# A split-precision transformer kernel on one core: attention 1 interleaved with pool projection and output slabs, first slabs in pieces, layer norms by column half

## The diff under test

The parts are these.

- First slabs: `x` and the first two weight slabs are loaded, split and multiplied in five pieces of 1, 1, 2, 2 and 2 blocks of 128 input rows. Slab 2 is split in two halves. ScalarE issues the first three loads of `x`; GpSimd's small loads wait for the third piece.
- Attention 1: the first tile of the pool projection is done half ahead of the first scores and half behind them, the probabilities are turned inside the pool part, and the output slabs stand between single values, scores and turns. The scores of groups 1 to 3 use one pair of PSUM banks, group 0 the other.
- Layer norms 0 and 1: the second tile's last products are done by column half, each half's sum and statistics are taken as it ends, and its turns stand inside the first tile's up projection. The up projection of the second tile goes by halves of its input rows.
- The last norm: the second tile's products, sums, squares and final product go by column half, and its last scaling is shared by VectorE and ScalarE.

The diff, cut to its core:

```diff
+        PIECES = [range(0, 1), range(1, 2), range(2, 4), range(4, 6), range(6, 8)]
+        piece_loaded = [sem(f"piece_loaded{i}") for i in range(len(PIECES))]
...
-        def scores_of(g):
-
-            pair = acc[:, 2 * (g % 2):2 * (g % 2) + 2, :].rearrange("p b (i n) -> p (b i) n", i=2)
+        def scores_of(g, a=None):
+
+            at = 2 * (min(g, 1) if a is att1 else g % 2)
+            pair = acc[:, at:at + 2, :].rearrange("p b (i n) -> p (b i) n", i=2)
...
+        def x_piece(ks, x=None):
+            return (hlf if x is None else x)[:, ks[0] // 4, ks[0] % 4 * SEQ:(ks[-1] % 4 + 1) * SEQ]
+
+        def x_part(i, ks):
+            return xt[:, i, ks[0]:ks[-1] + 1, :].rearrange("p k n -> p (k n)")
+
+        def w_piece(w, ks):
+            return w[:, ks[0] // 4, ks[0] % 4 * N:(ks[-1] % 4 + 1) * N]
+
+        def slab_half(w, m, half):
+            return w[:, m, half * D:(half + 1) * D]
...
-            for m in range(RAW):
-                if m < 2:
-
-                    sp.dma_start(hlf[:, m, :], dr["x_turned"][:, m, :]).then_inc(x_loaded[m], 16)
-                load(m)
-            for m in range(RAW, SLABS):
+            for i, ks in enumerate(PIECES):
+                if i >= 3:
+                    sp.dma_start(x_piece(ks), x_piece(ks, dr["x_turned"])).then_inc(piece_loaded[i], 16)
+                sp.dma_start(w_piece(raw, ks), dr["slabs"][ks[0] // 4][:, ks[0] % 4 * N:(ks[-1] % 4 + 1) * N])\
+                  .then_inc(piece_loaded[i], 16)
+            for m in range(2, SLABS):
...
+            pq.wait_ge(piece_loaded[2], 32)
...
+            for i, ks in enumerate(PIECES[0:3]):
+                act.dma_start(x_piece(ks), x_piece(ks, dr["x_turned"])).then_inc(piece_loaded[i], 16)
+            for i, ks in enumerate(PIECES):
+                act.wait_ge(piece_loaded[i], 32)
+                nc.scalar.activation(x_part(0, ks), x_piece(ks), ACT.Copy).then_inc(x_hi, 1)
+                nc.scalar.activation(w_piece(whi, ks), w_piece(raw, ks), ACT.Copy)\
+                  .then_inc(hi_done if ks[-1] % 4 == 3 else piece_hi, 1)
+            act.wait_ge(raw_loaded[2], 16)
+            for b in range(2):
+                nc.scalar.activation(slab_half(whi, 2, b), slab_half(raw, 2, b), ACT.Copy)\
+                  .then_inc(hi_done if b == 1 else piece_hi, 1)
+            splits.next = 3
...
-            for t in range(TT):
-                square(n7, t)
+            square(n7, 0)
+
+            act.wait_ge(n7.sq_ready, n7.tiles + 1)
+            for j, to, done in ((0, VAR + 1, first_sum), (1, SQ + 1, n7.sq_ready)):
+                act.wait_ge(n7.sum_ready, n7.groups + j + 3)
+                nc.scalar.activation(reg[:, JUNK + j * N:JUNK + (j + 1) * N], h[:, 1, j * N:(j + 1) * N], ACT.Square,
+                                     scale=D ** -0.5, accum_out=st[:, to:to + 1]).then_inc(done, 1)
+            act.wait_ge(product_ready, 1)
+            act.wait_ge(n7.rstd_ready, n7.tiles + 2)
+            x = xn_tile(1)[:, N:D]
+            nc.scalar.activation(x, x, ACT.Copy, scale=st[:, RSTD + 1:RSTD + 2]).then_inc(xn_ready_act, 1)
...
-            def layer(l, n, src, t, v):
-
-
-                acc_done(dve, src, 2 if src is w_out else 1, t == 1)
-                for j in range(2):
-                    step(nc.vector.scalar_tensor_tensor(half(t, j), half(t, j), ALPHA, acc[:, 2 * t + j, :],
-                                                        ALU.mult, ALU.add))
-                for j in range(2):
-                    step(nc.vector.bn_stats(st[:, BN + 6 * j:BN + 6 * j + 6], half(t, j)))
+            def layer_sum(src, t, j):
+
+                acc_done(dve, src, (2 if src is w_out else 1) + t, (t, j) == (1, 1))
+                step(nc.vector.scalar_tensor_tensor(half(t, j), half(t, j), ALPHA, acc[:, 2 * t + j, :],
+                                                    ALU.mult, ALU.add))
+                step(nc.vector.bn_stats(st[:, BN + 6 * j:BN + 6 * j + 6], half(t, j)))
+
+            def layer_stats(l, t):
+
                 nc.vector.bn_aggr(st[:, MV + 2 * t:MV + 2 * t + 2],
                                   st[:, BN:BN + 12].rearrange("p (c s) -> p c s", s=6)).then_inc(l.var_ready, 1)
+
+            def layer_rest(l, n, t, v):
+
                 dve.wait_ge(l.var_ready, t + 1)
                 vec_wait(v)
                 vec_wait(v + 1)
@@ -815,6 +870,17 @@
                         ins = nc.vector.scalar_tensor_tensor(to[:, k, :], src[:, k, :], st[:, at:at + 1],
                                                              hi[:, k, :], ALU.mult, ALU.subtract)
                 ins.then_inc(n.xt_ready, 1)
+
+            def layer_tile1(l, n, src, v):
+
+                layer_sum(src, 1, 0)
+                xt_lo(n, 0)
+                xt_lo(n, 1)
+                layer_sum(src, 1, 1)
+                layer_stats(l, 1)
+                layer_rest(l, n, 1, v)
+                xt_lo(n, 2)
+                xt_lo(n, 3)
...
+                if a is att1:
+                    maxima(0)
+                    splits.upto(end + 2)
+                    evacuate(w_in, len(IN_UNITS) - 2, IN_UNITS[-2])
+                    maxima(1)
+                    splits.upto(end + 3)
+                    between()
+                    splits.upto(end + 4)
+                    maxima(2)
+                    scaled(0)
+                    scaled(1)
+                    splits.upto(end + 5)
+                    turned(0)
+                    maxima(3)
+                    splits.upto(end + RING)
+                    scaled(2)
+                    scaled(3)
+                    filler()
+                    turned(1)
+                    return
                 maxima(0)
                 maxima(1)
                 splits.upto(end + 1)
                 between()
-                if a is att1:
-                    splits.upto(end + 2)
-                    maxima(2)
                 scaled(0)
                 scaled(1)
-                if a is att2:
-                    maxima(2)
+                maxima(2)
...
-            for j in range(2):
-                k = slice(4 * j, 4 * j + 4)
-                dve.wait_ge(x_hi, j + 1)
-                nc.vector.tensor_tensor(xt[:, 1, k, :].rearrange("p k n -> p (k n)"), hlf[:, j, :],
-                                        xt[:, 0, k, :].rearrange("p k n -> p (k n)"), ALU.subtract)\
-                  .then_inc(x_lo, 1)
-                splits.upto(j + 1)
+            parts = 0
+            for i, ks in enumerate(PIECES):
+                dve.wait_ge(x_hi, i + 1)
+                nc.vector.tensor_tensor(x_part(1, ks), x_piece(ks), x_part(0, ks), ALU.subtract).then_inc(x_lo, 1)
+                if ks[-1] % 4 == 3:
+                    dve.wait_ge(hi_done, ks[-1] // 4 + 1)
+                else:
+                    parts += 1
+                    dve.wait_ge(piece_hi, parts)
+                nc.vector.tensor_tensor(w_piece(wlo, ks), w_piece(raw, ks), w_piece(whi, ks), ALU.subtract)\
+                  .then_inc(lo_done if ks[-1] % 4 == 3 else piece_lo, 1)
+            for b in range(2):
+                if b == 0:
+                    dve.wait_ge(piece_hi, parts + 1)
+                else:
+                    dve.wait_ge(hi_done, 3)
+                nc.vector.tensor_tensor(slab_half(wlo, 2, b), slab_half(raw, 2, b), slab_half(whi, 2, b),
+                                        ALU.subtract).then_inc(lo_done if b == 1 else piece_lo, 1)
+            splits.next = 3
             step(nc.vector.memset(reg[0:HEADS, ONES:ONES + SEQ], 1.0))
-            dve.wait_ge(small_loaded, 7 * 16)
-            for n, u in enumerate(IN_UNITS[:-1]):
...
+            def first_sums():
+                dve.wait_ge(h_loaded, 16 * TT)
                 for j in range(2):
-                    xt_lo(n0, 2 * t + j)
+                    layer_sum(w_out, 0, j)
+                layer_stats(l0, 0)
+
+            attention(att1, DH1, WIDTH // P, WIDTH // P, w_in.end, mask_diagonal, pooled, first_sums)
+            layer_rest(l0, n0, 0, 0)
+            layer_tile1(l0, n0, w_out, 0)
             fused(mlp, f_mlp, None, squared_unit)
 
 
-            for t in range(TT):
-                layer(l1, n1, mlp, t, 2)
-                for j in range(2):
-                    xt_lo(n1, 2 * t + j)
+            for j in range(2):
+                layer_sum(mlp, 0, j)
+            layer_stats(l1, 0)
+            layer_rest(l1, n1, 0, 2)
+            layer_tile1(l1, n1, mlp, 2)
...
-            for t in range(TT):
-                for j in range(2):
-                    add_acc(n7, ffd, 2 * t + j, 0.5, 1, t == 1)
-                rms(n7, t, 11)
+            for j in range(2):
+                add_acc(n7, ffd, j, 0.5, 1, False)
+            rms(n7, 0, 11)
+
+            for j in range(2):
+                add_acc(n7, ffd, 2 + j, 0.5, 2, j == 1)
+                dve.wait_ge(n7.sum_ready, n7.groups + 3 + j)
+                if j == 0:
```

(188 more changed lines are left out.)

58 lines of the change are left out of this document (17 added, 41 removed).

## The computation

```python
def hybrid_mixer(x, w_in, b_f, pool_w, pool_scale, w_out):
    h = x @ w_in
    ...                       # h is cut into u, q, k, v and f_logit
    pool_out = pool_mixer(u, pool_w, pool_scale)
    attn_out = forgetting_attention(q, k, v, f_logit)
    return jnp.concatenate([pool_out, attn_out], axis=-1) @ w_out

def first_block(x, w_in, b_f, pool_w, pool_scale, w_out, ln1_g, ln1_b, w_mlp1, w_mlp2, ln2_g, ln2_b):
    for l in range(DEPTH):
        mix = hybrid_mixer(x, w_in[l], b_f[l], pool_w[l], pool_scale[l], w_out[l])
        x = layer_norm(ALPHA * x + mix, ln1_g[l], ln1_b[l])
        hid = jnp.square(jax.nn.relu(x @ w_mlp1[l]))
        x = layer_norm(ALPHA * x + hid @ w_mlp2[l], ln2_g[l], ln2_b[l])
    return x

def rmsnorm(x, g):
    xf = x.astype(jnp.float32)
    y = xf * lax.rsqrt(jnp.mean(xf * xf, axis=-1, keepdims=True) + EPS)
    return (y * g.astype(jnp.float32)).astype(x.dtype)

def second_block(...):
    ...
        h = h + 0.5 * swiglu(rmsnorm(h, norm_g[i, 2]), ffn_w_in[i, 1], ffn_w_out[i, 1])
    return rmsnorm(h, final_g)
```

## The kernel as it stood

| what | before |
|---|---|
| time, median of 3 | 1413.46 us |
| profiled execution, own time | 1411.4 us |
| profiled execution, span | 1409.7 us |
| TensorE busy (matmul) | 1378.2 us, 98% |
| VectorE busy | 964.9 us, 68% |
| ScalarE busy | 676.7 us, 48% |
| chain of work that ended last | PE 93%, DVE 3%, ACT 1%, DMA 1%, issue 1% |
| mean granted TensorE clock | 0.989 |

### Its profile

One profiled execution on the slowest core, in us unless ns is written; L12 is line 12 of the kernel. 1 busy time (PEld: TensorE's weight loads), 2 busy tenths in 40 slices (PEclk: granted clock), 3 DMA queues, 4 the chain that ended last, 5 costly groups with the idle time before them and its releaser, 6 DMA issues.

```text
span 1409.7 us, 18656 instructions
## 1 busy us (share of the span) xinstructions
PE 1378.2 (98%) x7514; PEld 1188.4 (84%) x7514; DVE 964.9 (68%) x1174; ACT 676.7 (48%) x824; POOL 49.2 (3%) x76
## 2 busy tenths in 40 slices
PE   6999999999999999999999999999999999999997
PEld 5878888888888889988888888888888888888886
DVE  5546766567766677877766667666667987686664
ACT  5432444445544454446544554554553544564442
POOL 1001000002000010001000000000000000000000
PEclk9889999999999999999999999999999999999999
DMA  8512845545555545245554536445384554365540
GB/s 323 220 57 96 296 179 181 199 158 189 200 193 203 201 170 217 93 149 194 216 202 179 191 118 257 182 179 184 136 305 166 204 209 187 131 226 201 202 149 30
DMA packets 37732, 259.91 MB, mean 184 GB/s; under 512 B 4344, under 2 KB 4384, under 8 KB 7696
## 3 DMA queue, kind: packets, MB, share of 16 engines
q1 hardware_dynamic: 34272, 245.38, 47.2%
q0 software_dynamic: 3376, 13.34, 2.6%
HBM read 257.65 MB, written 2.63 MB: 185 GB/s over the span
## 4 chain that ended last, share of the span: by engine, by line
PE 93%; DVE 3%; ACT 1%; issue 1%; DMA 1%; POOL 0%; DVEq 0%; POOLq 0%; SPq 0%; ACTq 0%
PE mm L1379 14%; PE tp L1379 14%; PE acc L1234 10%; PE acc L1236 9%; PE acc L1235 9%; PE mm L1386 7%; PE tp L1386 7%; PE mm L1234 5%; PE mm L1235 5%; PE mm L1236 5%; PE acc L1691 1%; PE acc L1333 1%; PE mm L1587 1%; PE mm L1405 1%; DVE wlo L742 1%
## 5 line engine op out<-in xcount | busy, mean ns | idle before, releaser
L742 DVE TENSOR_TENSOR wlo<-raw,whi 128x2048 fp32r<-128x2048 f32 x232 | 529.1, 2289 | 54.5 <-ACT whi L486 54.3
L486 ACT ACTIVATE whi<-raw 128x2048 fp32r<-128x2048 f32 x232 | 441.8, 1909 | 39.5 <-DMA raw<-slabs_dram 29.9
L1379 PE MATMUL mm<-xt,whi 128*128 128x512 f32 x896 | 234.7, 393 | 1.0 <-DVE xt L815 1.0
L1379 PE MATMUL tp<-xt,whi 128*128 128x512 f32 x896 | 234.0, 392 | 0.0
L1234 PE MATMUL acc<-whi,ht 128*128 128x512 f32 x576 | 226.9, 394 | 0.7 <-DVE ht L859 0.7
L1236 PE MATMUL acc<-whi,ht 128*128 128x512 f32 x576 | 224.4, 390 | 0.0
L1235 PE MATMUL acc<-wlo,ht 128*128 128x512 f32 x576 | 224.2, 389 | 0.0
L1379 PEld LDWEIGHTS mm<-xt,whi 128*128 128x128 f32 x896 | 160.3, 189 | 29.2 <-DVE xt L815 1.4
L1379 PEld LDWEIGHTS tp<-xt,whi 128*128 128x128 f32 x896 | 160.6, 189 | 27.6
L559 ACT ACTIVATE ht<-hid 128x256 fp32r<-128x256 f32 (+1 forms) x116 | 54.4, 469 | 168.3 <-DVE hid L909 124.2
L1386 PEld LDWEIGHTS tp<-xt,wlo 128*128 128x128 f32 x896 | 123.0, 190 | 9.3
(11 more groups left out here) (186 smaller groups left out, 1553.3 us busy)
## 6 DMA issues: line engine op xcount, KB each, us to landing
raw<-slabs_dram SPq DMA_DIRECT2D x232, 1024.0 KB, 4.9
vec<-vectors_dram POOLq DMA_DIRECT2D x12, 512.0 KB, 5.6
tables_dram<-table_dram POOLq DMA_DIRECT2D x1, 1536.0 KB, 9.5
hlf<-x_turned_dram SPq DMA_DIRECT2D x2, 512.0 KB, 6.9
h<-x_dram POOLq DMA_DIRECT2D x2, 512.0 KB, 4.1
htf<-tables_dram POOLq DMA_DIRECT2D x1, 1024.0 KB, 6.3
htf<-vectors_dram POOLq DMA_DIRECT2D x1, 1024.0 KB, 8.8
h<-bands_dram POOLq DMA_DIRECT2D x1, 768.0 KB, 8.4
```

The lines of the kernel that those rows point to most:

```text
L486: nc.scalar.activation(whi[:, m % RING, :], raw[:, m % RAW, :], ACT.Copy).then_inc(hi_done, 1)
L742: nc.vector.tensor_tensor(wlo[:, m % RING, :], raw[:, m % RAW, :], whi[:, m % RING, :], ALU.subtract).then_inc(lo_done, 1)
L1379: ins = nc.tensor.matmul(halves_of(out), w[0], xt[:, :, k, :], start=k == 0, stop=k == KD - 1)
```

## Measured

Faster: a run takes 1.2% less time than it did.

The changed kernel takes 1396.76 us, the median of 5 runs (1392.34 to 1397.45), against 1413.79 us in 5 runs of the kernel before (1412.99 to 1414.15). The ratio is 0.9878, with a 95% interval of 0.9867 to 0.989: 17 us, 1.2% faster. The forecast was 1394 us, with a range of 1386 to 1403.

A forecast was written before the change was run, and what follows sets the result against it. The prediction took TensorE, 98% busy, to bound the kernel, losing time by standing, half clock and the last norm. Start 6, attention 6, norms 6.5 and end 1.5 summed to 20 us: 1394 us, range 1386 to 1403.

The forecast's parts named there:

- The start, forecast at 6 us: First slabs: first matmul near 7 us instead of 13.36, later pieces keep up, no later wait before attention; 6 us gained.
- Attention, forecast at 6 us: Attention 1: of 25 us at 1.2 GHz, about half returns to full clock through full products between scores and turns; 6 us.
- The norms, forecast at 6.5 us: Layer norms 0 and 1: waits of 1.6 and 4.1 us and a clock fall costing 1.5 us nearly all hidden; 6.5 us.
- The end, forecast at 1.5 us: Behind the last matmul: only half a tile left, so half the last two products and of the sum before goes; 1.5 us.
- The strongest way to the other side: Attention: VectorE and ScalarE release TensorE, gaps lengthen half-clock stretches beyond the start's gain; about 1418 us; slower by over 0.2%: 0.03.

The follow-up runs named there:

- the first four experiments: Kernel before with start by pieces (0.9972), that with slabs 3 to 8 half loaded (1409.76 us), kernel before with norms changed (0.9966), changed kernel with whole first slabs (0.9918).

## Looking back

### Why the prediction was right in sum and wrong in two of its terms

The main cause of the 17 us is that TensorE, with the same 7514 matmuls, starts sooner, stands less and runs less at half clock, and that less work is left behind its last matmul. In the profiled executions, 14.7 us apart, attention 1 with its output slabs gave 5.4 us, the two layer norms 5.65, the start 3.1 and the end 0.5. All four of the forecast's terms (6, 6.5, 6 and 1.5 us, 20 in all) came out too large. The measured 17 us lies nearer to the 20 than the 14.7 of the profiles does because the profiled executions are a shorter one of the kernel before and a longer one of the changed kernel; that part of the agreement is luck. Put into the old kernel alone, the start gave 4.0 us (2.5 to 5.2), the norms 4.8 (3.3 to 6.4) and the attention 3.3 (1.8 to 4.5). Attention, norms and end together, with whole first slabs, gave 11.6 (9.5 to 13.7), about 3 more than the 4.8, 3.3 and 0.5 of these parts.

**The start, forecast at 6 us, kept 3.1: this term was mis-sized.** The forecast held that TensorE had no later wait before attention and that later pieces would keep up. The first matmul did come 7.1 us sooner (6.23 us). But the old kernel had no waits there because it started late. The lead was down to 5.4 us at the 13th matmul, which begins the third piece: TensorE waited 0.5 us for it, and ScalarE had waited 2.5 us for its load. Behind it TensorE waited 0.3 us for VectorE's evacuation of the first unit and, near 26 us, 1.1 us for the fifth slab, and 3.1 us of the lead were left at the first scores. With the start alone the first scores came only 1.5 us sooner, behind four waits of 3.0 us together. Where slabs 3 to 8 were loaded by half, with the same work on the engines, the wait of 1.5 us near 32 us went and the scores came 2.1 us sooner again. So the supply of slabs takes most of what an early start wins here. The rest is VectorE: with half loads its evacuation still held TensorE for 0.5 us and its split of the fifth slab for 0.4. Put back to whole first slabs, the changed kernel took 1400.78 us, 4.0 us more, so 3 to 4 us is what the start is worth.

The DMA engines moved 402 GB/s from 7 to 14 us in the changed kernel, and 372 from 30 to 50 us, where the kernel before had 393 and 335; their busy share from 7 to 50 us was 0.95 and 0.89. The Trainium skill, "DMA: Bandwidth & Descriptors", section Bandwidth, gives a core about 358 GB/s when both cores that share the device memory load, and a measured 425 GB/s for one core whose neighbour is idle. This kernel uses one core, and its windows lie between the two.

**Attention, forecast at 6 us from the clock alone, gave 5.4, but near half of it was not the clock: the number was close by luck.** The forecast held that half of some 25 us at half clock would go back to full clock. Half-clock time between 50 and 130 us fell from 23.9 to 17.0 us, by 6.9 and not by 12. Four kernels with the old order of attention give the price of it, from their first scores to the first up projection behind norm 0:

| kernel | at half clock, us | stretch, us |
|---|---|---|
| norms changed alone | 20.5 | 69.6 |
| before | 23.9 | 71.05 |
| start changed alone | 23.9 | 71.0 |
| start alone, half loads | 30.7 | 74.2 |

The slope is (74.2 - 69.6) / (30.7 - 20.5) = 0.45 us for each us at half clock, close to the half that the forecast took. So 6.9 us less are worth 3.1 of the 5.4 us. The other 2.3 roughly match the waits of 0.9, 1.0 and 0.8 us that TensorE had there and that the sum left out.

The code of attention is the same in all four, so 20.5 to 30.7 us is how far the half-clock time goes without a change of the order. The four kernels with the new order had 17.0 (the changed kernel), 17.1 (with whole first slabs), 13.6 (with VectorE's order at the end moved) and 17.2 us (the attention alone, up to its wait for norm 0). The two groups do not overlap, and the attention alone ran at a mean clock of 0.989 to 0.993 in ten runs where the kernel before had 0.987 to 0.990 in thirteen. So the new order does hold the clock better, but with one profile of each kernel the 3.1 us are a rough figure.

The order of attention alone did not bring it all: with the norms as before, TensorE stood 1.9 us for norm 0 and the clock fell to 0.67 behind that, and the stretch was only 1.9 us shorter. With the norms changed too and whole first slabs it was 5.4 shorter. The forecast priced the parts as if they were apart; these two are worth more together.

**The norms, forecast at 6.5 us, gave 5.65: right.** The waits of 4.1 and 1.6 us behind norms 1 and 0 became 0.4 and 0.2, and the clock stayed at 1.00 behind norm 1 where it had been 0.60. That fall was forecast to cost 1.5 us. In the old kernel with the early start and half loads the clock stayed at 1.00 behind the same wait of 3.0 us, and the projection there was 1.6 us shorter than with whole loads, where it fell. With the norms changed alone the stretch behind norm 1 took the same 16.76 us as in the whole change, instead of 21.90. Not foreseen were 1.3 us given back in the next layers (0.5 in the MLP, 0.8 behind norm 1), where the first down projections waited 0.3 and 0.6 us for their inputs, which they had not done before.

**The end, forecast at 1.5 us, gave 0.5: mis-sized.** The forecast halved VectorE's last products and last sum (1.41 and 1.29 us, whose halves make 1.35 and not 1.5) and did not look at VectorE's order. VectorE was at tile 0's scaled products until 1387.6 us and had the first half's sum and product before the second half's sum, which so began 1.1 us behind the last matmul. With that order moved, the time behind the last matmul fell from 7.15 to 6.5 us; it had been 7.67 before the change.

**The strongest way to the other side did not come.** In the interleaved attention VectorE and ScalarE released TensorE in time: it shows no wait for scores, probabilities or output slabs, and the stretches at half clock became shorter. The time of 1418 us that the forecast gave for this case was not worked out.

What stays open is why the clock falls where it does. In the scores and values of attention 1 TensorE counts as busy for 4.00 of 4 us in every window below full clock, in all eight kernels, so idle time in these windows does not explain it. It falls in the part made of scores and turned probabilities (4.00 us busy of 4 from 62 to 66 us, clock 0.50 before and 0.56 after). The Trainium skill, "TensorE: Matmul & The Clock Gate", section "Why this matters for your kernels", warns of idle gaps. The fall behind norm 1 in the kernel before came after one (3.0 us), which agrees, but with half loads the same gap of 3.0 us was followed by a clock of 1.00, and the falls in attention came without one.

### What to carry to other kernels

An early start is worth only what the supply behind it can follow: before it is priced, ask when each later tile lands and is split, and subtract the waits that the late start had hidden. Parts of a change that meet at one wait are not additive; here a faster attention alone ran into norm 0, and needed that norm's sums ahead of its last work. Where the last matmul's result goes through several engines, look at what else stands in the first engine's queue just then.

### What the runs showed that was not expected

- The same kernel's mean clock differs from run to run. The five runs of the changed kernel took 1392.3 and 1392.9 us at a mean granted clock of 0.997, and 1396.8 to 1397.5 us at 0.992 to 0.993. The profiled one is of the second kind. The 16 runs of the kernel before beside the first four experiments took 1411.3 to 1412.0 us at 0.989 to 0.990, or 1413.5 to 1414.4 us at 0.987 to 0.988. In the eight profiled executions most of the half-clock time lies in attention 1; in the others its place was not recorded. A single profile of such a kernel is one draw: with the same code in attention the stretch differed by up to 4.6 us in the old order (69.6 to 74.2) and by 1.6 in the new one.
- The first matmuls of a run come 0.43 us apart instead of 0.23, as the same products do at half clock in attention (56 to 58 us in the changed kernel), while the granted clock of their windows reads 1.00. The half pace at the start is not in that column. How many there are is a draw too: with the old start 6 in the kernel before, 10 with the attention alone and 13 with the norms alone, and 11 in the changed kernel. Ahead of the third piece they cost nothing where TensorE then waits for it; in the old start each costs 0.2 us.
- GpSimd's addition on one column took 0.19 us in the changed kernel and 0.47 us in the one with VectorE's order moved, where VectorE was busy beside it. That this is the cause was not tested, and a busy VectorE alone is not enough: another operation of GpSimd on one column took 0.22 us in the changed kernel beside VectorE's last sum.
